# The bridge into the first feed-forward layer: second root behind two tiles of residual, with identity products behind the last sums

### What does this kernel compute?

```python
x = x + gt1 * rms_norm(y, norm_g[i, 1])
h = modulate(rms_norm(x, norm_g[i, 2]), sh2, sc2)
x = x + gt2 * rms_norm(squared_relu_mlp(h, mlp_w1[i], mlp_w2[i]), norm_g[i, 3])
```

### What does the change do?

The merged bridge's order on VectorE becomes: grow two tiles, split one weight panel, update the sums, add one tile, take the second root, grow one more; then in the loop scale, low, add and grow, where a tile is grown three rounds ahead and added one round ahead. Before, five tiles were grown and four added ahead of the second root's use. The mixer's output product gets eight 128x128 identity products on TensorE behind its last sums, with no wait of their own.

```diff
                 if tail:
                     count, out, ready = tail
-                    pe.wait_ge(*ready)
+                    if ready is not None:
+                        pe.wait_ge(*ready)
                     for _ in range(count):
                         nc.tensor.matmul(out, core.ident[:, :], core.ident[:, :], start=True, stop=True)
...
-    AHEAD = 5
-
...
         dve.wait_ge(*self.first.ready())
         grow(0)
         grow(1)
+        weights(1)
+        self.sums.update(dve, self.first)
         add(0)
-        weights(1)
+        self.root.vector(dve)
         grow(2)
-        add(1)
-        self.sums.update(dve, self.first)
-        grow(3)
-        add(2)
-        self.root.vector(dve)
-        grow(4)
-        add(3)
         dve.wait_ge(*self.root.ready())
         for k in range(self.kt + 1):
-            n = k + self.AHEAD
-            if n < self.kt:
-                grow(n)
             if k < self.kt:
                 scale(k)
-            weights(1)
-            if n <= self.kt:
-                add(n - 1)
             if k >= 1:
                 self.scaling.low(dve, k - 1)
+            weights(1)
+            if k + 1 < self.kt:
+                add(k + 1)
+            if k + 3 < self.kt:
+                grow(k + 3)
...
-                gemm_split(core, [w_out], sides, held=3, rooted=True, derived=derive(
+                gemm_split(core, [w_out], sides, held=3, rooted=True, tail=(8, core.psum[:, 4, 0:P], None), derived=derive(
```

### What does the profiler show before the change?

How to read it: one execution, slowest core, us unless ns; L and a number is a source line. 1 busy time by engine, 2 the same in 40 slices (tenths; PEclk the granted TensorE clock), 3 DMA queues, 4 the chain that set the end, 5 groups by cost and what they waited for, 6 DMA issues and landing times. The chain is left out here.

```text
span 2778.9 us, 66765 instructions
## 1 busy us (share of the span) xinstructions
PE 2629.9 (95%) x29396; PEld 2282.4 (82%) x29396; DVE 1795.6 (65%) x2853; ACT 1204.2 (43%) x1885; POOL 31.8 (1%) x46
## 2 busy tenths in 40 slices
PE   8999989999999999788888889999999999999998
PEld 4977989999998799577777777788887776788887
DVE  6666875654557875688888867745567546576632
ACT  5227443222223744555566545432334547444421
POOL 0011000000000000000000000000000000000000
PEclk9999989999999999899999999999999999999999
DMA  7420324433442333300011121655522110222332
GB/s 271 137 92 24 105 72 133 133 122 129 129 141 65 125 101 114 113 13 28 28 39 36 32 67 53 220 174 190 178 92 76 47 61 10 87 94 99 97 91 85
DMA packets 87699, 271.10 MB, mean 98 GB/s; under 512 B 9378, under 2 KB 13602, under 8 KB 87332
## 3 DMA queue, kind: packets, MB, share of 16 engines
q1 hardware_dynamic: 84004, 259.24, 28.6%
q10 hardware_dynamic: 3456, 8.39, 0.9%
HBM read 251.34 MB, written 16.25 MB: 96 GB/s over the span
## 5 line engine op out<-in xcount | busy, mean ns | idle before, releaser
L771 DVE TENSOR_TENSOR weights_low<-raw_weights,weights_high 128x1024 fp32r<-128x1024 f32 (+2 forms) x299 | 332.1, 1111 | 586.6 <-ACT weights_high L725 585.8
L725 ACT ACTIVATE weights_high<-raw_weights 128x1024 fp32r<-128x1024 f32 (+2 forms) x299 | 288.5, 966 | 813.6 <-PE psum L269 793.7
L269 PE MATMUL psum<-mixed_high,weights_high 128*128 128x384 f32 (+2 forms) x1240 | 326.9, 340 | 10.4 <-ACT pool_u L1375 4.9
L269 PE MATMUL psum<-mixed_low,weights_high 128*128 128x384 f32 (+2 forms) x1240 | 322.8, 339 | 3.7 <-DVE mixed_low L1944 2.7
L269 PE MATMUL psum<-mixed_high,weights_low 128*128 128x384 f32 (+2 forms) x1240 | 325.2, 339 | 0.0
L269 PEld LDWEIGHTS psum<-mixed_high,weights_high 128*128 128x128 f32 x1240 | 224.9, 189 | 15.9 <-issue 7.7
L269 PE MATMUL psum<-mlp_in_high,weights_high 128*128 128x512 f32 x592 | 231.8, 392 | 3.7 <-DVE weights_low L771 3.1
L269 PEld LDWEIGHTS psum<-mixed_low,weights_high 128*128 128x128 f32 x1240 | 225.0, 189 | 8.4 <-DVE mixed_low L1944 4.6
L269 PE MATMUL psum<-mlp_in_high,weights_low 128*128 128x512 f32 x592 | 230.7, 390 | 0.0
L269 PE MATMUL psum<-mlp_in_low,weights_high 128*128 128x512 f32 x592 | 228.5, 390 | 2.1 <-DVE mlp_in_low L1357 2.1
L269 PEld LDWEIGHTS psum<-mixed_high,weights_low 128*128 128x128 f32 x1240 | 225.8, 189 | 1.9
(11 more groups left out here) (659 smaller groups left out, 5412.6 us busy)
## 6 DMA issues: line engine op xcount, KB each, us to landing
raw_weights<-in_mlp_w SPq DMA_DIRECT2D x104, 512.0 KB, 4.4
mod_space<-in_ada SPq DMA_DIRECT2D x56, 512.0 KB, 3.7
pool_u<-in_ada SPq DMA_DIRECT2D x56, 512.0 KB, 3.8
raw_weights<-in_w_up SPq DMA_DIRECT2D x44, 512.0 KB, 3.2
raw_weights<-in_mlp_w SPq DMA_DIRECT2D x48, 256.0 KB, 3.5
work<-in_ada SPq DMA_DIRECT2D x21, 512.0 KB, 5.1
raw_weights<-in_w_down SPq DMA_DIRECT2D x16, 512.0 KB, 3.5
raw_weights<-in_w_in SPq DMA_DIRECT2D x12, 512.0 KB, 4.0
```

The lines of the kernel that those rows point to most:

```text
L269: last = nc.tensor.matmul(out[:, a, :] if wide else out, weights, x[:, at, t0:t1], start=first, stop=final)
L725: nc.scalar.activation(halves_of(ph, j)[0], raw_of(ph, j), ACT.Copy).then_inc(high.sem, 1)
L771: nc.vector.tensor_tensor(lo, raw_of(ph, j), hi.bitcast(F32), ALU.subtract).then_inc(split.sem, 1)
```

### How long did it take before?

| | |
|---|---|
| time, median of 3 | 2780.82 us (2776.3 to 2780.9) |
| profiled execution: time, span | 2780.72 us, 2778.9 us |
| PE busy | 2629.9 us (95%) |
| PE weight loads busy | 2282.4 us (82%) |
| DVE busy | 1795.6 us (65%) |
| ACT busy | 1204.2 us (43%) |
| mean DMA rate | 98 GB/s |

### What was predicted before the run?

VectorE's order of work was taken to bound the bridge. The third panel waits until 372.8 to 375, then 19.8 us of products and 1 to 2 us for the clock: +0.3 to +4.5, taken +1.8, 2782.6 us, range 2778 to 2787.

### Faster or slower?

Change in run time: +0.24%.

| | before | after |
|---|---|---|
| time, median of 20 runs each | 2780.05 us (2775.83 to 2783.4) | 2786.39 us (2780.07 to 2790.58) |
| ratio, 95% interval | | 1.0024 (1.0018 to 1.003) |
| profiled execution: time, span | 2780.72 us, 2778.9 us | 2789.58 us, 2787.8 us |
| PE busy | 2629.9 us (95%) | 2638.6 us (95%) |

The account below looks back on a forecast made before the run.

Parts of the forecast that it names:

- the early start is spent at the wait for the last growth: Bridge: TensorE starts products about 4 to 5.5 us earlier, then waits before the third panel until 372.8 to 375.
- the identity products serve the clock, with no time of their own in the sum: Before the cross sums: identity products are there to lift TensorE's half clock; no length was counted for them.
- the first scaling would start 5.8 us earlier: VectorE before the loop: three growths at 1.05 us and three additions at 0.87 go, moving 359.96 to near 354.2.
- the 3.8 us that it allowed for slow cross sums: VectorE before the loop: scaling starts about 2 us later than 354.2 if the 24 cross sums stay at half clock.
- the stop would lower the clock and cost 1 to 2 us: TensorE at the third panel: a stop of about 6 us may lower the clock, adding 1 to 2 us.
- The likeliest time: Whole kernel: 2782.6 us, taking +1.8 us from a bridge outcome of +0.3 to +4.5 us.
- the sum's own upper bound: Bridge: products end at up to 395 plus 2 us for the clock, against 392.3, giving at most +4.5 us.
- The range: Whole kernel: predicted time between 2778 and 2787 us.
- The strongest way to a slower kernel: Third panel: wait ends at 375, clock stays at half for 8 us behind it, about +7 us, 2788 us.
- The chances: Whole kernel: faster 0.04, same 0.82, slower 0.14.

### Why the prediction came out as it did

The main cause of the slower kernel: the new order leaves the growth of the last tiles for later, and the third weight panel's products may not start until all eight tiles are grown, since they write the PSUM banks that hold the first root. TensorE stood 5.94 us at that wait, started the third panel 2.9 us later than before, and then ran at half clock, where the 19.8 us of products that were left took 22.5. That makes the 5.6 us by which the bridge grew, from 51.45 to 57.04 us between the start of the last sums of y squared and the first product behind the three joint panels; the whole kernel lost 6.3 us (0.24%), and the 5.6 us lie within the interval of that (0.18 to 0.30%, 5.0 to 8.3 us).

- *That the early start is spent at the wait for the last growth* was right. TensorE's first product of the layer came 3.2 us earlier than before, counted from the last sums, and nothing of it was left at the wait. With that wait moved from tile 2 to tile 4, and nothing else changed, the bridge went from 57.04 to 50.41 us. Of these 6.6 us, 1.3 us belong to another wait, behind the joint products, that the later third panel covers; to the end of the joint products the bridge went from 55.7 to 50.6, and had 50.1 in the kernel before. VectorE's order as such is therefore no loss of more than 0.5 us: that run had it too.
- *That the identity products serve the clock, with no time of their own in the sum,* was the step that failed. They took 3.58 us on TensorE and ended 1.8 us behind the last work of the other engines (345.75 against 343.95 in the trace after), so the next block began 5.3 us after the last sums began instead of 3.5. They did in part what the forecast said they were for: the 24 cross sums took 3.56 us and not 5.12, and the update of the sums did not wait for them, where without the identity products it waited 1.3 us. That gave back 1.2 to 1.3 us. Alone, on the old order, they lengthened the bridge by 1.8 to 1.9 us, since nothing there waited for the cross sums; beside the new order they cost 0.5 to 0.6 us.
- *That the first scaling would start 5.8 us earlier* was too much, as was the 3.8 us that it allowed for slow cross sums. The count behind it was right: three growths and three additions went, for in the kernel before a sixth tile was grown between the wait for the second root and the first scaling. But the scaling started 14.5 us after the last sums instead of 17.8, 3.2 us earlier: 1.8 us went to the identity products and 0.6 us to a wait for the second root's spread. So the wait for the last growth ended at 33.2 us where the forecast had at most 32.8 (375 on the clock of the trace before).
- *That the stop would lower the clock and cost 1 to 2 us* was right in kind and too small: it cost 2.7 us. The granted clock was 1.00 in the six microseconds that held the last products ahead of the stop and 0.66 in the ten that held the stop and the restart. With TensorE kept at work through the wait by repeated products, the third panel started at the same time (33.3 us) and the bridge was 2.6 us shorter: so that part is the clock's. The Trainium skill's page "TensorE: Matmul & The Clock Gate", section "What's actually happening", says that half rate is the default and that activity releases it; this trace agrees, with products of 384 columns at 0.32 us each behind the stop and 0.17 later.
- *The likeliest time*, 1.8 us above before, was a third of what came, because the terms for the identity products, the first scaling and the clock all erred to the same side. The bridge's 5.6 us lies above the sum's own upper bound of 4.5 us. The range held the time by 0.6 us, and only because it reached beyond the sum (2787 us against about 2785): that is in part luck.
- *The strongest way to a slower kernel*, a wait that ends at 375 and eight microseconds at half clock behind it, about 7 us, is nearly what came: the wait ended at 375.4 on the clock of the trace before, and the products ran at half clock for about 6 us (374.0 to 379.9 in the trace after).
- *The chances:* an unchanged time was given 0.82 and a slower one 0.14, without a line between them. Against a line of 2% the measured 0.24% is unchanged; but its interval excludes zero, so the kernel did get slower, nearly in the way that was given the small chance.

The loss can be avoided, but no gain of the new order is shown. With the third panel four tiles behind the others, and no identity products, the kernel was 0.11% faster than before (interval 0.02 to 0.20%) and the bridge 1.5 us shorter; 1.3 us of that is the wait behind the joint products, and to their end the bridge took 50.1 us in both. The old order with the same later panel was not run.

### What carries over to other kernels?

When work is moved from in front of a loop into it, look for every later wait on that work as a whole ("all grown"), not only for the tile that is needed first, and put the wait where the moved work now ends. Filler on an engine is priced at its own length against the end of the block that it stands in, and is only worth it where something waits for what the faster clock shortens. When one more edit turns a loss into a gain, make that edit in the old kernel too before the gain is put down to the change. A stop that the timeline puts down to "issue" may be a semaphore wait all the same: compare it with the end of the other engine's instruction that sets the semaphore.

### What did the runs show of the hardware?

The identity products did not keep the clock up, they brought it back, and not for long. It had fallen about the last sums, products of one column with a rest of 0.54 us between their two halves: in the run of the new order alone it fell within the second half, which took 2.09 us, against 1.50 in the kernel before. In the four microseconds that held nearly all identity products the clock was granted at 0.57, near the lower of its two levels (1.2 of 2.4 GHz); the six products that spread the first root, one microsecond behind them, then took 0.87 us, and 1.54 without them. The cross sums followed, 24 products of one column. TensorE was busy with them throughout, but the clock went from 1.00 to 0.50 while they ran, and the spread of the second root took 1.54 us with and without identity products. The view by stage of the change, PE alone:

```profile
342.00:346.00 4.00, 3.75 (x19) 0.57 0.00 0
347.50:348.50 1.00, 1.00 (x12) 1.00 0.00 0
349.50:350.50 1.00, 1.00 (x7) 0.50 0.00 0
```

And short rests did not cost the clock: with the third panel four tiles behind, TensorE was busy for 6.95 us of the ten from 364 to 374, with waits of 0.7 us in each round, and the clock stayed at 1.00. The same view of that kernel:

```profile
364.00:374.00 10.00, 6.95 (x33) 1.00 0.00 0
```
